# The next item's gate product moved ahead of the current item's down product in a fused S5, attention and MoE layer

### Which function is being tuned?

```python
def expert_block(args):
    tok, e = args
    xb = hf[tok]
    a = jax.nn.silu(xb @ w_gate[e]) * (xb @ w_up[e])    # each 2048 x 512, float32
    return a @ w_down[e]                                # 512 x 2048, float32
...
out = jnp.zeros((n_tok, dm), hf.dtype).at[buf_tok].add(ys * buf_w[:, None].astype(ys.dtype))
...
return rms_norm(x, final_norm_w)
```

### What does the change do?

- TensorE computes the gate product of item 0 ahead of the loop. In the loop, item i's up product comes first, then the turn of the scatter weights, the gather, the sums and both turns, then the whole gate product of item i+1, and only then down and scatter of item i. The loop runs over all items but the last; the last item is written out behind it without a gather and without a next gate.
- Both gate chunks of item i+1 must have landed before item i's down. SyncE's order of fills stays gate, up, down.
- One semaphore counted all used chunks before; now there is one each for gate, up and down. PSUM copies wait on these, and two extra waits of TensorE with their signals fall away.
- The activation's turn goes to another PSUM bank, as the gate's bank is taken by the next item.
- ScalarE copies the next item's gate result before it copies item i's down results. Behind the loop it does half of the squares of the final norm between the copies of the last down blocks, and its Sqrt preparation ahead of them.
- The table of items gets the number of items minus one as a second entry.

```diff
+            def slot_back(i, c):
+                sp.wait_ge(S[("gate_used", "up_used", "down_used")[c // 2]], i * 2 + c % 2 - 1)
+            with sp.Fori(1, n_items) as i:
+                new = sp.value_load(tab_new[:, bass.ds(i, 1)], min_val=0, max_val=1)
+                with sp.If(new > 0):
...
                     for c, (src, kind) in enumerate(expert_chunks(bass.ds(e, 1))):
-                            sp.wait_ge(S["item_chunk"], i * 6 + c - 5)
+                        slot_back(i, c)
                         fill(c, src, kind)
...
-            with act.Fori(0, n_items) as i:
+            act.wait_ge(S["gate_used"], 2)
+            act.activation(gu[:, 0]..., pb[2][:]..., ACT.Copy).then_inc(S["gate_sb"], 1)
+            with act.Fori(0, n_last) as i:
                 act.activation(ang[:, 16:17], ident[:, 0:1], ACT.Sigmoid)
-                act.wait_ge(S["gate_ps"], i + 1)
-                act.activation(gu[:, 0]..., pb[2][:]..., ACT.Copy).then_inc(S["gate_sb"], 1)
...
                 act.activation(sge, pb[4][:, 0:P], ACT.Sigmoid).then_inc(S["sig_ok"], 1)
+                act.wait_ge(S["gate_used"], i * 2 + 4)
+                act.activation(gu[:, 0]..., pb[2][:]..., ACT.Copy).then_inc(S["gate_sb"], 1)
                 act.wait_ge(S["sc_ps"], i * 8 + 1)
                 for n in range(4):
                     act.wait_ge(S["dn_ps"], i * 4 + n + 1)
                     act.activation(ys_hi[:, n], pb[5 + n % 2][:], ACT.Copy).then_inc(S["dn_hi"], 1)
...
+            act.activation(ang[:, 16:17], ident[:, 0:1], ACT.Sqrt)
+            act.wait_ge(S["sc_ps"], i * 8 + 1)
+            for n in range(4):
+                act.wait_ge(S["dn_ps"], i * 4 + n + 1)
+                act.activation(ys_hi[:, n], pb[5 + n % 2][:], ACT.Copy).then_inc(S["dn_hi"], 1)
+                if n >= 2:
+                    final_squares(n - 2)
+            final_squares(2)
+            final_squares(3)
...
+            def project(part, i, loads):
+                pe.wait_ge(S[("gate_sb", "up_sb")[part]], i + 1)
+                for c in range(2):
+                    s_ = EXP_SLOT[2 * part + c]
+                    pe.wait_ge(full[s_], loads * 16 + 16 * FILLS[s_])
+                    wv = chunk3(s_)
+                    for kk in range(CH):
...
+                    ins.then_inc(S[("gate_used", "up_used")[part]], 1)
...
+            def act_turn(i):
                 pe.wait_ge(S["ag_ok"], i + 1)
-                pe.transpose(pb[2][:, 0:P], ag, ident[:]).then_inc(S["at_ps"], 1)
-                pe.wait_ge(S["at_ok"], i + 1)
+                pe.transpose(pb[4][:, 2 * P:3 * P], ag, ident[:]).then_inc(S["at_ps"], 1)
...
+            pe.wait_ge(S["xt_sb"], 1)
+            project(0, 0, 1)
+            with pe.Fori(0, n_last) as i:
+                loads = pe.value_load(tab_l[:, bass.ds(i, 1)], min_val=1, max_val=NE)
+                project(1, i, loads)
+                swr_turn(i)
+                pe.wait_ge(S["sel_ok"], i + 2)
+                gather()
+                sums(i)
+                next_turn(i)
+                act_turn(i)
+                ahead = pe.value_load(tab_l[:, bass.ds(i + 1, 1)], min_val=1, max_val=NE)
                 pe.wait_ge(S["xt_sb"], i + 2)
+                project(0, i + 1, ahead)
+                out_of_expert(i, loads, None, True)
+            i = n_last
+            loads = pe.value_load(tab_l[:, bass.ds(i, 1)], min_val=1, max_val=NE)
+            project(1, i, loads)
+            swr_turn(i)
+            sums(i)
+            act_turn(i)
+            out_of_expert(i, loads, None, False)
```

More of the change, by code:

```diff
@@ L43 @@
 MAXI = 48
+MINI = 2 * T // CAP
 NORM_EPS, SUBLN_EPS = 1e-6, 1e-5
@@ L289, in hybrid_block @@
             "cbd_zero scan_ok sbd_zero lsum_ok lexp_ok ss2_done root2_done lg_ps gex_in gex_ok m_ok cnt_ps tab_ok "
-            "iota_ok acc_ok tabc_ok tab_ps fw_in sel_ok xg_ps xg_sb xt_ps xt_sb gate_ps gate_sb up_ps up_sb "
+            "iota_ok acc_ok tabc_ok tab_ps fw_in sel_ok xg_ps xg_sb xt_ps xt_sb gate_sb up_sb "
             "sum_ps sig_ok swr_ok swt_ps swt_sb gcol_ok ag_ok at_ps at_ok dn_ps dn_hi dn_lo piece_used whi_ok wlo_ok hx_ok hl_ok d_in "
-            "gb_in hi_ok lo_ok half_used alo_ok si_ok istep sc_ps sc_free item_chunk fss_done "
-            "froot_done out_ok out_in").split()}
+            "gb_in hi_ok lo_ok half_used alo_ok si_ok istep sc_ps sc_free fss_done "
+            "gate_used up_used down_used froot_done out_ok out_in").split()}
         full = [sem(f"slot{i}_full") for i in range(SLOTS)]
@@ L467, in _ @@
             sp.wait_ge(S["tab_ok"], 1)
[L468 to L474, removed]
-                            sp.wait_ge(S["item_chunk"], i * 6 + c - 5)
-                            fill(c, src, kind)
+            n_items = sp.value_load(tab_n[:, 0:1], min_val=MINI, max_val=MAXI)
+            def slot_back(i, c):
[3 more added lines that the diff above has]
+                with sp.If(new > 0):
+                    e = sp.value_load(tab_e[:, bass.ds(i, 1)], min_val=0, max_val=NE - 1)
+                    for c, (src, kind) in enumerate(expert_chunks(bass.ds(e, 1))):
+                        slot_back(i, c)
+                        fill(c, src, kind)
             for t in range(TT):
@@ L740, in _ @@
             act.wait_ge(S["tab_ok"], 1)
-            n_items = act.value_load(tab_n[:, 0:1], min_val=1, max_val=MAXI)
+            n_items = act.value_load(tab_n[:, 0:1], min_val=MINI, max_val=MAXI)
+            n_last = act.value_load(tab_n[:, 1:2], min_val=MINI - 1, max_val=MAXI - 1)
             act.sem_inc(S["gate_sb"], 1)
-            with act.Fori(0, n_items) as i:
+            act.wait_ge(S["gate_used"], 2)
+            act.activation(gu[:, 0].rearrange("p (k j) -> p k j", k=FK), pb[2][:].rearrange("p (j k) -> p k j", k=FK), ACT.Copy).then_inc(S["gate_sb"], 1)
+            with act.Fori(0, n_last) as i:
                 act.activation(ang[:, 16:17], ident[:, 0:1], ACT.Sigmoid)
-                act.wait_ge(S["gate_ps"], i + 1)
-                act.activation(gu[:, 0].rearrange("p (k j) -> p k j", k=FK), pb[2][:].rearrange("p (j k) -> p k j", k=FK), ACT.Copy).then_inc(S["gate_sb"], 1)
                 act.wait_ge(S["swt_ps"], i + 2)
@@ L757, in _, with final_squares @@
                     act.activation(ys_hi[:, n], pb[5 + n % 2][:], ACT.Copy).then_inc(S["dn_hi"], 1)
-            act.activation(sge[:, 0:1], ident[:, 0:1], ACT.Sqrt)
-            for n in range(4):
+            i = n_last
+            def final_squares(n):
                 act.wait_ge(S["sc_free"], n_items * 8 + 2 * n + 1)
@@ L763, in _ @@
                     act.activation(h2[:, t, cols], x_t[:, t, cols], ACT.Square, accum_out=sq8[:, t, n:n + 1]).then_inc(S["fss_done"], 1)
+            act.activation(ang[:, 16:17], ident[:, 0:1], ACT.Sigmoid)
+            act.wait_ge(S["swt_ps"], i + 2)
+            act.activation(swd, pb[5][:, 0:T], ACT.Copy, accum_out=gcol).then_inc(S["gcol_ok"], 1)
+            act.wait_ge(S["sum_ps"], i + 1)
+            act.activation(sge, pb[4][:, 0:P], ACT.Sigmoid).then_inc(S["sig_ok"], 1)
+            act.activation(ang[:, 16:17], ident[:, 0:1], ACT.Sqrt)
[7 more added lines that the diff above has]
+            final_squares(3)
             act.wait_ge(S["froot_done"], 1)
@@ L1376, in _ @@
             steps(v.tensor_reduce(cols4[:, 0:3], cmp3, AX.X, ALU.add))
-            v.tensor_copy(cols4[:, 3:4], be[:, NE - 1:NE])
+            v.scalar_tensor_tensor(cols4[:, 3:4], pidx[:, 0:1], -1.0, be[:, NE - 1:NE], ALU.mult, ALU.add)
             steps(v.tensor_tensor(cols4[:, 2:3], cols4[:, 1:2], cols4[:, 2:3], ALU.subtract))
@@ L1389, in _ @@
             xT_out()
-            n_items = v.value_load(tab_n[:, 0:1], min_val=1, max_val=MAXI)
+            n_items = v.value_load(tab_n[:, 0:1], min_val=MINI, max_val=MAXI)
+            n_last = v.value_load(tab_n[:, 1:2], min_val=MINI - 1, max_val=MAXI - 1)
             v.sem_inc(S["up_sb"], 1)
@@ L1393, in _ @@
             v.wait_ge(S["acc_ok"], 8)
-            with v.Fori(0, n_items) as i:
+            with v.Fori(0, n_last) as i:
                 v.wait_ge(S["swt_ps"], i + 1)
@@ L1411, in _ @@
                 v.tensor_scalar(swt, pb[5][:, 0:T], 0.0, None, ALU.not_equal).then_inc(S["swt_sb"], 1)
-                v.wait_ge(S["up_ps"], i + 1)
+                v.wait_ge(S["up_used"], i * 2 + 2)
                 v.tensor_copy(gu[:, 1].rearrange("p (k j) -> p k j", k=FK), pb[3][:].rearrange("p (j k) -> p k j", k=FK)).then_inc(S["up_sb"], 1)
@@ L1420, in _ @@
                 v.wait_ge(S["at_ps"], i + 1)
-                v.tensor_copy(aTe.rearrange("p k s -> p (k s)"), pb[2][:, 0:P]).then_inc(S["at_ok"], 1)
+                v.tensor_copy(aTe.rearrange("p k s -> p (k s)"), pb[4][:, 2 * P:3 * P]).then_inc(S["at_ok"], 1)
                 def down_low(n):
@@ L1441, in _, with down_low, accumulate @@
                 accumulate(3)
+            i = n_last
+            v.wait_ge(S["swt_ps"], i + 1)
+            v.wait_ge(S["sc_free"], i * 8 + 1 + SC0)
```

(96 more changed lines are left out.)

### Where does the old version spend its time?

How to read it: one execution, slowest core, us unless ns; L and a number is a source line. 1 busy time by engine, 2 the same in 40 slices (tenths; PEclk the granted TensorE clock), 3 DMA queues, 4 the chain that set the end, 5 groups by cost and what they waited for, 6 DMA issues and landing times.

```text
span 1670.3 us, 23344 instructions
## 1 busy us (share of the span) xinstructions
PE 1379.6 (83%) x8519; PEld 792.3 (47%) x8520; DVE 908.9 (54%) x1783; ACT 524.9 (31%) x800; POOL 43.4 (3%) x62
## 2 busy tenths in 40 slices
PE   6999999999989999788677776777777777767675
PEld 5788887777877888522222222222222222222221
DVE  3789887378746655345344443534454544435354
ACT  5554454465544434112121121212121212212122
POOL 5000000000000011000000000000000000000000
PEclk9999999999999999789888898888999988989888
DMA  8743665655654656599999999999959999999994
GB/s 235 161 158 99 183 191 169 187 163 143 198 177 176 223 180 252 206 389 428 431 428 428 428 430 428 428 427 431 428 244 429 427 428 431 428 428 429 430 427 208
DMA packets 101917, 522.61 MB, mean 313 GB/s; under 512 B 19792, under 2 KB 24224, under 8 KB 76912
## 3 DMA queue, kind: packets, MB, share of 16 engines
q1 hardware_dynamic: 100176, 519.12, 79.2%
q0 software_dynamic: 1264, 1.83, 0.5%
q10 hardware_dynamic: 432, 1.06, 0.2%
HBM read 515.42 MB, written 2.10 MB: 310 GB/s over the span
## 4 chain that ended last, share of the span: by engine, by line
PE 51%; DMA 36%; DVE 6%; ACT 3%; issue 2%; SPq 1%; PEldq 0%; POOL 0%; DVEq 0%; ACTq 0%
DMA ring<-in_expert_w_down 35%; PE pb L1523 16%; PE pb L1670 11%; PE pb L1854 11%; PE pb L1868 3%; PE pb L1869 2%; PE pb L1820 2%; DVE ring_r L862 1%; PE pb L1558 1%; PE pb L1786 1%; ACT ring_r L499 1%; ACT r L631 1%; PE pb L1567 1%; SPq L455 1%; PE pb L1655 0%
## 5 line engine op out<-in xcount | busy, mean ns | idle before, releaser
L1523 PE MATMUL pb<-ring_r,ht_r 128*128 128x512 f32 x1024 | 328.0, 402 | 6.2 <-DVE ring_r L862 4.9
L1854 PE MATMUL pb<-r,z 128*32 128x512 f32 x528 | 182.8, 805 | 126.4 <-DMA ring<-in_expert_w_down 124.5
L1425 DVE TENSOR_TENSOR ypk_r<-pb,z_r 128x512 fp32r<-128x512 f32 x132 | 91.3, 692 | 256.3 <-ACT z_r L757 256.3
L1523 PEld LDWEIGHTS pb<-ring_r,ht_r 128*128 128x128 f32 x1024 | 191.5, 191 | 49.3 <-issue 7.8
L757 ACT ACTIVATE z_r<-pb 128x512 fp32r<-128x512 f32 x132 | 78.9, 598 | 374.2 <-PE pb L1854 374.2
L862 DVE TENSOR_TENSOR ring_r<-ring,ring_r 128x1024 fp32r<-128x1024 f32 x128 | 155.4, 1223 | 63.1 <-ACT ring_r L499 59.4
L499 ACT ACTIVATE ring_r<-ring 128x1024 fp32r<-128x1024 f32 x128 | 134.6, 1058 | 163.2 <-PE pb L1523 139.3
L1854 PE MATMUL pb<-ring,z 128*32 128x512 f32 x528 | 182.7, 807 | 0.0
L1432 DVE TENSOR_TENSOR xa<-xa,pb 128x512 f32<-128x512 f32 x264 | 169.4, 681 | 8.0 <-PE pb L1869 7.5
L1868 PE MATMUL pb<-z_r,ht_r 128*128 128x512 f32 x264 | 130.3, 494 | 29.8 <-DVE xa L1432 17.9
L1868 PEld LDWEIGHTS pb<-z_r,ht_r 128*128 128x128 f32 x264 | 54.1, 205 | 170.8 <-DVE xa L1432 112.5
(11 more groups left out here) (347 smaller groups left out, 1864.5 us busy)
## 6 DMA issues: line engine op xcount, KB each, us to landing
ring<-in_w_in SPq DMA_DIRECT2D x128, 512.0 KB, 3.7
s<-in_expert_w_gate SPq DMA_DIRECT2D x32, 2048.0 KB, 19.5
ring<-in_expert_w_gate SPq DMA_DIRECT2D x32, 2048.0 KB, 22.7
ring<-in_expert_w_up SPq DMA_DIRECT2D x32, 2048.0 KB, 23.5
r<-in_expert_w_up SPq DMA_DIRECT2D x32, 2048.0 KB, 26.7
r<-in_expert_w_down SPq DMA_DIRECT2D x32, 2048.0 KB, 15.9
ring<-in_expert_w_down SPq DMA_DIRECT2D x32, 2048.0 KB, 20.3
ring<-in_w_out SPq DMA_DIRECT2D x8, 2048.0 KB, 8.0
```

The costliest lines, as they stand in the source:

```text
L1425: v.tensor_tensor(ys_lo[:, n], pb[5 + n % 2][:], ys_hi[:, n].bitcast(F32), ALU.subtract).then_inc(S["dn_lo"], 1)
L1523: ins = pe.matmul(pb[b0 + t][:], x_, w_[:, kk, :], start=(kt == 0 and j == 0), stop=(kt == KT - 1 and j == 2))
L1854: ins = pe.matmul(pb[5 + n % 2][32 * k:32 * k + 32, :], aTe[:, k, :], wv[:, n * BLK:(n + 1) * BLK], start=True, stop=True)
```

### How long did it take before?

| | before |
|---|---|
| device time, median | 1671.6 us |
| profiled execution, own time | 1672.07 us |
| its span | 1670.3 us |
| PE busy | 1379.6 us (83%) |
| DVE busy | 908.9 us (54%) |
| ACT busy | 524.9 us (31%) |
| mean granted TensorE clock | 0.921 |
| chain that ended last: DMA of the down weights | 35% |
| chain that ended last: PE | 51% |

### What was predicted before the run?

The prediction took the experts to be bound by the weight stream at 428 GB/s. It summed 1671.6 + 50 us of stream idle time - 4 us of savings = 1718 us, range 1680 to 1748 us.

### Faster or slower?

New time over old: 1.0225, so slower.

The changed kernel took 1708.53 us (median of 2 runs, 1707.57 to 1709.5) against 1671.6 us: a ratio of 1.0225, 95% interval 1.0208 to 1.0241, slower by 36.9 us.

What follows compares the result with a forecast made beforehand.

Steps and rivals of the forecast that it cites:

- late return of the down slots: At item i's down: waiting for item i+1's gate, two chunks or 9.8 us later, gives the down slots back late.
- some 31 gaps: Weight stream in about 31 items: idle 0.5 to 2.2 us per item, about 1.6 us likelier, 50 us in all.
- no gain from shorter work on TensorE: Experts: the stream is full already, so a gain over 2% has nowhere to come from; chance 0.02.
- The likelier case: Second gate product at half clock, some 3.4 us, as TensorE idles ahead of both gate chunks; about 1.6 us idle each.
- the short end of the range: Down fill issued 9.0 to 10.7 us after the second gate chunk lands; the short end is 9.0 us.
- the 0.3 us put down for signals: Between second gate chunk's landing and the next down fill's issue: 0.3 us of signals, beside gate product and down.
- The rival named: TensorE holds full clock through gate product and down: 0.4 us idle per item, 1681 us; within 2%, chance 0.36.
- the start of the down fill: Down fill's data begin about 1.3 us after its issue, so 10.3 to 12.0 us after the second gate chunk's landing.
- less 4 us: Savings set against the 50 us: some 3 us at the two-item expert and about 1 us at the end.
- A gain of 3 us at the two-item expert: Lull at the expert with two items: shrinks by some 3 us, since the gate slots come free early.
- 1 us at the end: The end behind the last down: shrinks by about 1 us.
- The down waits of the kernel before: TensorE in the kernel before: waits 4.87 us for each down, so shortening only its work does not help.

### Why was the prediction right, and the two sizes in it that were wrong?

**The main cause.** The kernel is slower because the changed order hands the two SBUF slots of the down weights back just as the weight stream runs dry. The DMA engines, not TensorE, bound the experts: 428 GB/s throughout before the change. Six slots hold the six 2 MB chunks of one expert, and SyncE asks for them in the order gate, up, down, each once its slot is free. When down of an item has to wait for the gate of the next, the down slots come free two chunks later, and the stream has only the two up chunks, 9.8 us, to bridge it. In the changed kernel the down fill was issued at 1042.44 us and the last packets ahead of it began before 1042.5; the stream then moved 131 GB/s for 2 us, 1.4 us lost, and the period went from 29.28 to 30.68 us. Only the fill order had to be changed to show it: with up of this item, gate of the next, down of this item, and TensorE's order left as it was, the kernel took 1661.33 us, ratio 0.9941 (0.9924 to 0.9957) to the kernel before. With TensorE's order alone put back it took 1668.31 us, so the semaphores and the rest cost nothing.

**The sum of it.** 29 periods of 1.40 us more are 41 us. The 70 us with the two-item expert lose 6.4 us less to idle DMA engines, and the end behind the last down weights is 2.6 us shorter. That leaves 32 of the 36.9 us measured. Counted the other way, by bytes moved between 735 us and the landing of the last down weights, the stream lost 20.2 us up to 1190 us and 23.8 us from 1260 us more than before and 6.4 us less between: 37.6 us, against 38.1 us by which that landing is later.

**The mechanism: right.** The prediction was 1718 us, with 1680 to 1748 us as its range, for the reason just told: late return of the down slots, some 31 gaps, no gain from shorter work on TensorE because the stream is full. That it is a deadline and not the amount of work was shown by moving 3.4 us of added matmuls: between the gate product and down they cost 104 us (1812.24 us, period 34.1 us), ahead of the gate product 12 us (1720.66 us, period 30.7 us).

**The clock: wrong.** The likelier case was taken to be the second gate product at half clock, because TensorE idles ahead of both gate chunks, with the fill up to 10.7 us behind the landing. In the trace the first gate product ran at half clock (3.64 us, behind 5.37 us of idle) and the second, after only 1.24 us of idle, at full clock (1.92 us) in every regular period (granted clock 0.50 and 1.00). The fill came 8.7 us behind the landing, 0.3 us below the short end of the range, as the 0.3 us put down for signals were under 0.1 us. The rival named, full clock through the second product and down, 0.4 us per item and 1681 us, had the clock right and the gap wrong. The fear was not idle, though: when the down blocks were put ahead of the scatters, the second gate product ran at half clock for most or all of its time in 15 of 29 periods, and these lost 0.5 to 2.3 us of the stream, the others at most 0.4.

**When the stream runs dry, and what a start costs: wrong by 1.2 us together, the other way.** The time was counted from the landing of the second gate chunk, as if its data stopped there, so that 9.8 us of up chunks would last until 9.8 us behind it, and the start of the down fill was put at 1.3 us. By that arithmetic the fill, 8.7 us behind the landing, leaves a gap of 0.2 us; 1.4 us was measured. The packets in the trace show both terms. The gate chunk's last packets ended at 1033.09 us on the mean of the 16 DMA engines and at 1033.26 us on the slowest, and the landing came at 1033.70 us: 0.6 us of the up chunks' time was gone by then. Their last packets ended at 1042.85 us on the mean. The down fill, issued at 1042.44 us, had its first packets begin at 1043.67 us on the mean, and they took 1.16 us each instead of 0.61: the engines stood still for 0.8 us and lost 0.6 us more on slow first packets, so that the start cost 1.8 us and not 1.3.

In the kernel before, the landing lags more, as is seen where nothing follows in the stream: hardly anything new begins from 1215 us on (33 GB/s), and the down product begins at 1217.24 us. The last packets ended at 1215.27 us on the mean and at 1216.68 us on the slowest engine, and the landing came 0.42 us behind that, at 1217.10 us.

```profile
1215.00:1217.00 2.00, 0.00 (x0) 0.00 (x0) 0.00 (x0) 0.00 (x0) 0.00 (x0) 0.50 0.08 33
```

```profile
1217.24 1.07 PE L1854 MATMUL pb<-r,z 128*32 128x512 f32 x2 [3.88 <-DMA ring<-in_expert_w_down]
```

The Trainium skill, page "DMA: Bandwidth & Descriptors", section "Anatomy of one DMA — SWDGE (gpsimd) path", says that the semaphore of a transfer fires only once the write of the last byte is confirmed, and that this makes up most of a fixed cost of some 2 us. These fills go through the hardware queue. The trace agrees on the order, data first and then the semaphore, but not on the size: 0.42 and 0.44 us lie between the end of the last packet and the landing in the two cases above. The rest of the lag, 0.2 and 1.4 us, is the slowest engine's distance from the mean.

**Partly luck.** The errors in the clock and in the gap pull against each other. With the clock as it was and the rest as predicted, the sum is 1671.6 us and 31 gaps of 0.2 us, less 4 us: 1674 us, well within 2%. That 1718 us came near the 1708.53 us measured, and on the right side of 2%, is owed to the slower clock standing in for a later landing and a dearer start.

**The small terms.** A gain of 3 us at the two-item expert was predicted and 6.4 us measured; 1 us at the end, and 2.6 us measured. Of the latter, 1.0 us is the clock: the last item's first two down blocks took 2.62 us instead of 3.64, behind 0.79 us of idle time and not 4.50. The down waits of the kernel before were put at 4.87 us each; there were 29 of them, 4.3 us on the mean and 4.9 us at most, and the sum does not use them.

**What stays open.** With one of the two gate chunks moved ahead the kernel took 1676.87 us at the median, with executions from 1666.1 to 1685.2 us. The only trace is of the fastest; why the others lose more was not seen.

### What carries over to other kernels?

When weights stream through slots that just hold one unit, moving a consumer ahead of another is half a change: the fills must be issued in the order of use, or the slot that is read later is refilled too late. For each fill compare two times in the trace, the issue and the moment at which the DMA engines have nothing left; while the issue is earlier by more than a start costs, the stream has no gap, and once it is later, each microsecond ahead of the slot's return costs a microsecond per period even if the engine idles elsewhere in it. Count that margin from where the bandwidth drops (here a fill issued at the drop lost 1.4 us, so it would have to be issued about that much earlier, by estimate) and not from the landing, which waits for the slowest DMA engine, and leave room for half clock.

### What did the runs show of the hardware that was not expected?

- A 2 MB fill issued just as the stream runs dry loses 1.4 us of transfer time: 131 GB/s over the 2 us behind the issue, 404 GB/s after them. The engines stand still for 0.8 us on the mean (packets end at 1042.85, begin at 1043.67 us), and the first packets behind the pause take 1.16 us instead of 0.61.
- The 16 DMA engines do not end a chunk together. In the full stream of the kernel before, from 736 us to the lull at 1215 us, the slowest ended each chunk 1.2 to 1.5 us behind the mean, and 0.3 to 0.4 us after the lull; in the changed kernel, whose stream pauses once per item, it was 0.1 to 0.4 us from 752 us on. The landing came 0.42 to 0.46 us after the slowest engine's last packet.
- TensorE at half clock (granted clock 0.50) was back at full clock (1.00) after one product and a short pause: 3.64 us of work at half clock, 1.24 us idle, then full clock. With 3.4 us of added matmuls in the idle time ahead of it the first product ran at full clock too (1.92 us), and the mean granted clock of the profiled execution rose from 0.927 to 0.98, while the kernel got 12 us slower.
